# One more weight place and fewer split buffers, a reordered start, and a paired last gate chunk in a streamed trunk layer

### Which function is being tuned?

```
a = rmsnorm(x, norm_mix)
hq, hf, hi, hg, aq, ak, av = split(a @ w_in)          # 7 x 1024 columns
y = concat(hgrn2(hq, hf, hi, hg), chunk_attention(aq, ak, av, rel_bias))
h = x + y @ w_out
u = causal_conv3(rmsnorm(h, norm_ffn) @ w_up) + conv_b # 2 x 5632 columns
h = h + (silu(u_gate) * u_val) @ w_down
gate = sigmoid(rmsnorm(h, norm_ple) @ w_ple_gate)
h = h + gate * (p @ w_ple_proj)
out = rmsnorm(h, final_norm)
```

### What was edited?

- The ring has 8 places in place of 7; the buffers of high parts are 4 in place of 6, so that splitting runs 3 halves ahead in place of 5.
- x's region is laid out anew. `y_hi` moves to the place of `n_hi`, so the four `stream_high(0, c)` wait for the end of the output projection. The sixth spare place comes free with the history (`HIST_AT[1] + 2`) in place of after the last value half, and is used until U6 in place of U2.
- At the start 13 matmuls of ones run first; no squares stand between the first window tiles; the norm's sum comes one half later, as narrow matmuls, and the row of factors is made from a diagonal (`norm_rows`) in place of a 512-wide square root and reciprocal. The constants come through SyncE's queue.
- The last gate chunk is done in pairs as the other chunks are, with its upper half copied and added, and its two raw halves move from 4 and 5 to 0 and 2.
- Taps, gating and turns of h stand some halves later.

```
-RING = 7
+RING = 8
-NHIGH = 6
+NHIGH = 4
 AHEAD = NHIGH - 1
...
-WHOLE = {..., ("G", 2, 6), ("G", 3, 4), ("G", 3, 5)}
+WHOLE = {..., ("G", 2, 6), ("G", 3, 0), ("G", 3, 2)}
...
-        H_TURN[LAST[_kind, _c] + (3 if _c < DC - 1 else 2)] = (_r, _c)
+        H_TURN[LAST[_kind, _c] + (2 if _c == DC - 1 else (3, 7)[_r])] = (_r, _c)
...
-FIRST_FREE += [REC_AT[1] + 3] * 2 + [HIST_AT[1] + 2] * 3 + [LAST["V", 3] + 4]
-LAST_HELD = [HALVES] * (RING + PAIRS) + [LAST["U", 0]] * 2 + [HALVES] * 2 + [LAST["U", 14], LAST["U", 2]]
+FIRST_FREE += [REC_AT[1] + 3] * 2 + [HIST_AT[1] + 2] * 4
+LAST_HELD = [HALVES] * (RING + PAIRS) + [LAST["U", 0]] * 2 + [HALVES] * 2 + [LAST["U", 14], LAST["U", 6]]
...
             def stream_high(r, c):
                 act.wait_ge(nf_ready, DC * r + c + 1)
+                if r == 0:
+                    act.wait_ge(half_done, LAST["O", DC - 1] + 1)
...
-                if m in EARLY_SQ:
-                    square(EARLY_SQ[m])
-            for m in range(len(EARLY_SQ), 8):
+            for m in range(KT):
+                if m % 4 == 0 and m < 12:
+                    high(4 + m // 4)
                 square(m)
-            high(4)
...
-            nc.vector.reciprocal(rstd[:], root[:]).then_inc(rstd_ready, 1)
+            for j in range(ST):
+                inst = nc.vector.tensor_scalar(diag[:, j * P:(j + 1) * P], ident[:], tok_rstd[:, j:j + 1], None, ALU.mult)
...
-                    if n == LAST["U", j] + 7:
+                    if n == LAST["U", j] + 9:
                         tap_last(j)
...
             def window_norm():
                 pe.wait_ge(sq_added, KT - 1)
-                nc.tensor.matmul(bank[7][:], ones[:], sq_sum[:], start=True, stop=True)
...
+            def norm_rows():
+                pe.wait_ge(diag_ready, 1)
+                for j in range(ST):
+                    mm = nc.tensor.matmul(bank[7][:, j * P:(j + 1) * P], ones[:], diag[:, j * P:(j + 1) * P],
+                                          start=True, stop=True)
+                mm.then_inc(rows_done, 1)
...
-                    elif i < DC - 1:
-                        mm = paired_columns(n, k, bank[4 + i], n_both, KT, (n_ready, DC) if i == 0 else None)
+                    if n in SPLITS:
+                        mm = paired_columns(n, k, bank[4 + i], n_both, KT, ready)
                     else:
-                        mm = own_columns(n, k, bank[4 + i][0:OWN, :], n_both[:, :, 0:OWN], n_both[:, :, OWN:], 0, OWN, KT)
+                        mm = whole_columns(n, k, bank[4 + i], n_both, ready)
...
+            for _ in range(WARM):
+                nc.tensor.matmul(bank[7][:, 0:P], ones[:], ones[:], start=True, stop=True)
             first_tiles(0)
```

More of the change, by code:

```diff
@@ L57 @@
 SQUARES = 6
-EARLY_SQ = {4: 0, 6: 1, 8: 2, 10: 3, 12: 4}
-RING = 7
+WARM = 13
+NORM_AT = 5
+RING = 8
 PAIRS = KT // 2
@@ L103 @@
 HALVES = len(OF)
-WHOLE = {("G", 0, 5), ("G", 1, 5), ("G", 2, 3), ("G", 2, 6), ("G", 3, 4), ("G", 3, 5)}
+WHOLE = {("G", 0, 5), ("G", 1, 5), ("G", 2, 3), ("G", 2, 6), ("G", 3, 0), ("G", 3, 2)}
 SPLIT_HALVES = [_n for _n in range(HALVES) if OF[_n] not in WHOLE]
@@ L128 @@
     SC_AT.append(max([LAST["K", _h] + 2, AQ_T[_h // GH] + 1] + [x + 2 for x in SC_AT[-1:]]))
-    KEYS_AT.append(max([LAST["K", _h] + 1] + [x + 1 for x in SC_AT[_h - 2:_h - 1] if _h >= 2]))
+    KEYS_AT.append(max([LAST["K", _h] + 1, NORM_AT + 4] + [x + 1 for x in SC_AT[_h - 2:_h - 1] if _h >= 2]))
     PT_AT.append(max([step_after(SC_AT[-1], 3.5)] + [x + 1 for x in PT_AT[-1:]]))
@@ L253, in build @@
         cursor[0] = window_at
+        y_hi = put("y_hi", [P, KT, T], F32R)
+        assert cursor[0] <= window_end
+        cursor[0] = window_at
         gain_row = put("gain_row", [P, D // 2])
@@ L273, in build @@
         sq_sum = put("sq_sum", [P, S])
+        cursor[0] = score_at + 2 * 4 * S
+        diag = put("diag", [P, S])
         cursor[0] = score_at
@@ L288, in build @@
         k_sig = put("k_sig", [P, S])
-        root = put("root", [P, S])
         o_gate, o_sq, o_rs = k_sig, f_sig, f_pre
@@ L311, in build @@
         cursor[0] = bias_at
-        qg = [put(f"qg{g}", [P, S]) for g in range(2)]
-        kg = [put(f"kg{g}", [P, S]) for g in range(2)]
-        fg = [put(f"fg{g}", [P, 1024]) for g in range(2)]
+        qg, kg, fg = {}, {}, {}
+        for g in (1, 0):
+            qg[g], kg[g], fg[g] = put(f"qg{g}", [P, S]), put(f"kg{g}", [P, S]), put(f"fg{g}", [P, 1024])
         assert cursor[0] <= bias_end and after_spare <= bias_end
@@ L322, in build @@
         cursor[0] = xs_at
+        aq = put("aq", [P, HEADS, T])
+        cursor[0] = after_spare
         iv = put("iv", [P, ST, S])
         gate = put("gate", [P, HEADS, T])
+        assert cursor[0] >= xs_at
         prob_t = put("prob_t", [P, HEADS, ST, T])
-        hist_at = cursor[0]
         k_hist = [put(f"k_hist{g}", [P, GH, HIST]) for g in range(2)]
         assert cursor[0] <= xs_end
-        cursor[0] = xs_at
-        aq = put("aq", [P, HEADS, T])
         cursor[0] = xs_end - 4 * UW
         spare.append(put_unit("spare4"))
[L334 to L337, removed]
+        cursor[0] = xs_end - 2 * 4 * UW
         spare.append(put_unit("spare5"))
-        cursor[0] = xs_end - 2 * 4 * UW - 4 * KT * T - 4 * S
+        cursor[0] -= 4 * UW + 4 * S
         first_h_sq = put("first_h_sq", [P, S])
@@ L347, in build @@
         h = put("h", [P, D])
+        assert cursor[0] <= xs_end - 2 * 4 * UW - 4 * S
         rows_at = cursor[0]
@@ L385, in build @@
         const_in = sem("const_in")
+        eye_in = sem("eye_in")
         h_in = sem("h_in")
@@ L394, in build @@
         root_ready = sem("root_ready")
+        tok_ready = sem("tok_ready")
+        diag_ready = sem("diag_ready")
+        rows_done = sem("rows_done")
         rstd_ready = sem("rstd_ready")
@@ L519, in _ @@
             for u in range(2, HALVES // 2):
+                if u == RING:
+                    sp.dma_start(ident[:], eye).then_inc(eye_in, 16)
+                    sp.dma_start(lbl[:], lb_logits).then_inc(const_in, 16)
+                    sp.dma_start(hgn[:], hg_gain).then_inc(const_in, 16)
+                    sp.dma_start(flag[:], halo_flag).then_inc(const_in, 16)
+                    sp.dma_start(mask[:], masks).then_inc(const_in, 16)
+                    sp.dma_start(p_own[:], pT).then_inc(const_in, 16)
+                    sp.dma_start(bias[0:T], bias_rows).then_inc(const_in, 16)
+                    sp.dma_start(conv_c[:], conv).then_inc(const_in, 16)
                 if before[u] is not None:
                     sp.wait_ge(half_done, 2 * before[u] + 2)
-                elif slot_of[u] == PLACES - 1:
-                    sp.wait_ge(y_att, 2)
                 elif slot_of[u] >= RING + PAIRS + 2:
@@ L600, in copy_own @@
                 if i == 0:
-                    act.wait_ge(rstd_ready, 1)
+                    act.wait_ge(tok_ready, 1)
                 if i >= 2:
@@ L736, in sigmoid_gate @@
                 sig = g_sig[c % 2][0:OWN, :]
[L737 to L744, removed]
+                act.wait_ge(gate_summed, c + 1)
+                nc.scalar.activation(sig, sig, ACT.Sigmoid, scale=h_rstd[0:OWN, 1:2]).then_inc(gs_ready, 1)
             act.dma_start(gain[:], gains).then_inc(gain_in, 16)
@@ L764, in _ @@
                     high(3)
-                if m in EARLY_SQ:
-                    square(EARLY_SQ[m])
-            for m in range(len(EARLY_SQ), 8):
+            for m in range(KT):
+                if m % 4 == 0 and m < 12:
+                    high(4 + m // 4)
                 square(m)
-            high(4)
[L770 to L783, removed]
+            high(7)
+            high(8)
+            high(9)
             act.wait_ge(ms_done, 1)
-            nc.scalar.activation(root[:], bank[7][:], ACT.Sqrt, bias=eps[:], scale=1.0 / D)
             nc.scalar.activation(tok_root[:, 0:ST], bank[6][:, 0:2 * ST].rearrange("p (j two) -> p j two", two=2)[:, :, 0],
@@ L798, in _ @@
                         copy_own(i, kind, c)
-                for c in range(DC - 1):
+                for c in range(DC):
                     if n == LAST["G", c] + 1:
                         upper_gate(c)
-                if n - 2 in H_TURN:
-                    stream_high(*H_TURN[n - 2])
-                if 6 < n + AHEAD < HALVES and n > 1 and n + AHEAD in SPLITS:
+                for at, (r, c) in H_TURN.items():
+                    if n == (at + 2 if r else max(at + 2, LAST["O", DC - 1] + 1)):
+                        stream_high(r, c)
+                if n == NORM_AT + 3:
+                    act.wait_ge(rows_done, 1)
+                    nc.scalar.activation(rstd[:], bank[7][:], ACT.Copy).then_inc(rstd_ready, 1)
+                if 9 < n + AHEAD < HALVES and n + AHEAD in SPLITS:
                     high(n + AHEAD)
@@ L847, in _ @@
                         copy_u(j)
-                    if n == LAST["U", j] + 7:
+                    if n == LAST["U", j] + 9:
                         tap_last(j)
```

(62 more changed lines are left out.)

### What does the profiler show before the change?

How to read it: one execution, slowest core, us unless ns; L and a number is a source line. 1 busy time by engine, 2 the same in 40 slices (tenths; PEclk the granted TensorE clock), 3 DMA queues, 4 the chain that set the end, 5 groups by cost and what they waited for, 6 DMA issues and landing times.

```text
span 962.6 us, 10854 instructions; the slowest of 8 cores (960.1 to 962.6 us)
## 1 busy us (share of the span) xinstructions
PE 913.6 (95%) x4102; PEld 625.5 (65%) x4102; DVE 671.6 (70%) x760; ACT 571.8 (59%) x747; POOL 93.5 (10%) x76
## 2 busy tenths in 40 slices
PE   5899999999999999999999999999999998998886
PEld 4776677777888888888865555555555554454442
DVE  4887556565663433222479889999999999999875
ACT  5754555555222222211467888888888887977765
POOL 0000000000000000000000033333333332000001
PEclk9999999999999999999999999999999999989998
DMA  9994556554222253375499999999999999999992
GB/s 271 311 277 175 176 174 215 184 213 154 71 82 88 88 175 114 149 253 184 178 322 330 332 319 347 342 342 328 342 340 334 338 339 346 332 341 342 341 334 93
DMA packets 35662, 241.00 MB, mean 250 GB/s; under 512 B 4502, under 2 KB 4886, under 8 KB 7446
## 3 DMA queue, kind: packets, MB, share of 16 engines
q1 hardware_dynamic: 34000, 237.26, 72.5%
q10 hardware_dynamic: 1610, 3.06, 1.3%
HBM read 239.77 MB, written 0.52 MB: 250 GB/s over the span
## 4 chain that ended last, share of the span: by engine, by line
PE 56%; DVE 28%; ACT 6%; DMA 5%; issue 3%; SPq 1%; ACTq 0%; DVEq 0%
DVE ring_lo L892 21%; PE bank L1287 6%; PE bank L1289 6%; PE bank L1288 6%; PE bank L1301 5%; PE bank L1302 5%; PE bank L1303 5%; PE bank L1249 5%; PE bank L1251 5%; PE bank L1250 5%; DMA ring<-in_weights 4%; DVE spare_lo L892 3%; ACT w_hi L585 3%; ACT tap L712 2%; DMA xs<-in_x 1%
## 5 line engine op out<-in xcount | busy, mean ns | idle before, releaser
L892 DVE TENSOR_TENSOR ring_lo<-ring,w_hi 128x1024 fp32r<-128x1024 f32 x380 | 463.1, 1258 | 171.9 <-ACT w_hi L585 170.7
L585 ACT ACTIVATE w_hi<-ring 128x1024 fp32r<-128x1024 f32 x380 | 384.0, 1056 | 217.7 <-PE bank L1289 103.4
L1301 PE MATMUL bank<-w_hi,n_hi 128*66 128x512 f32 x352 | 139.0, 395 | 0.5 <-DVE n_lo L1098 0.5
L1302 PE MATMUL bank<-w_hi,n_lo 128*66 128x512 f32 x352 | 138.3, 393 | 0.0
L1303 PE MATMUL bank<-ring_lo,n_hi 128*66 128x512 f32 x296 | 116.5, 393 | 0.0
L552 POOL TENSOR_TENSOR tap<-tap,tap 128x256 f32<-128x256 f32 x22 | 36.3, 1652 | 686.8 <-DVE tap L1108 686.8
L1287 PE MATMUL bank<-w_hi,a_hi 128*128 128x512 f32 x256 | 101.4, 396 | 0.0
L1288 PE MATMUL bank<-w_hi,a_lo 128*128 128x512 f32 x256 | 99.6, 389 | 0.0
L1249 PE MATMUL bank<-a_hi,w_hi 128*128 128x512 f32 x224 | 89.8, 401 | 1.3 <-DVE ring_lo L892 1.3
L892 DVE TENSOR_TENSOR spare_lo<-spare,w_hi 128x1024 fp32r<-128x1024 f32 x56 | 68.5, 1240 | 28.0 <-ACT w_hi L585 28.0
L1251 PE MATMUL bank<-a_hi,ring_lo 128*128 128x512 f32 x224 | 87.4, 390 | 0.0
(11 more groups left out here) (213 smaller groups left out, 1172.6 us busy)
## 6 DMA issues: line engine op xcount, KB each, us to landing
ring<-in_weights SPq DMA_DIRECT2D x191, 1024.0 KB, 13.3
spare<-in_weights SPq DMA_DIRECT2D x28, 1024.0 KB, 11.4
xs<-in_x SPq DMA_DIRECT2D x8, 512.0 KB, 12.7
ring<-in_weights SPq DMA_DIRECT2D x4, 512.0 KB, 21.1
bias<-in_bias ACTq DMA_DIRECT2D x1, 1056.0 KB
ring<-in_weights SPq DMA_DIRECT2D x4, 256.0 KB, 8.2
h<-in_x_own ACTq DMA_DIRECT2D x1, 528.0 KB
gain_row<-in_gain_rows ACTq DMA_DIRECT2D x1, 512.0 KB, 9.6
```

The source lines that it names most:

```text
L585: nc.scalar.activation(high_part(n), raw(n), ACT.Copy).then_inc(hi_ready, 1)
L892: nc.vector.tensor_tensor(low_part(n), raw(n), high_part(n).bitcast(F32), ALU.subtract).then_inc(lo_ready, 1)
L1301: nc.tensor.matmul(out, x_hi[:, kt, t0:t1], hi, start=kt == 0, stop=False)
L1302: nc.tensor.matmul(out, x_lo[:, kt, t0:t1], hi, start=False, stop=False)
```

### How fast was the old version?

| what | value |
|---|---|
| median time of 3 runs | 966.87 us (966.18 to 969.25) |
| time of the profiled execution | 964.55 us |
| its span (slowest core) | 962.6 us |
| TensorE matmul busy | 913.6 us (95%) |
| VectorE busy | 671.6 us (70%) |
| ScalarE busy | 571.8 us (59%) |
| read from HBM | 239.77 MB, 250 GB/s over the span |

### What was predicted before the run?

The weight stream was taken to bound the kernel from about 480 us on, so units loaded ahead count. Terms 3.07 + 1.5 + 1.5 + 1.5 - 1 = 6.6 us gave 960.3 us, between 955.5 and 967.

### Faster or slower?

The kernel now needs 0.67% less time.

The changed kernel takes 960.96 us (median of 4 runs, 960.23 to 962.24) against 966.52 us before. That is 5.6 us faster by the medians (a ratio of 0.9942), inside the forecast range; the ratio on record, which is not that of the two medians, is 0.9933, with a 95% interval of 0.9919 to 0.9946, or 6.5 us. The profiled execution took 960.23 us.

A forecast was written before the change was run, and what follows sets the result against it.

The forecast's parts named there:

- the sum: Whole kernel: 3.07 + 1.5 + 1.5 + 1.5 - 1 = 6.6 us gained.
- The stream bounds the kernel from 480 us on: From about 480 us: DMA share jumps from 0.37 to 1.00, stays near 1.00 at about 341 GB/s.
- the eighth ring place: When the weight stream becomes full: one more unit loaded ahead, 3.07 us gained.
- the sixth spare: Around 550 us: place free earlier and used longer, up to one more unit ahead, counted as half, 1.5 us.
- The start: Kernel start: 512-wide matmul of ones goes, squares no longer hold first tiles back, narrow matmuls come in; 1.5 us gained.
- charge: Between O and U: TensorE's wait for four high parts, and shorter split buffers, mostly taken up by the stream; 1 us lost.
- The last gate chunk: Kernel end: raw halves move away, four matmuls not six, against a copy and an add of some 0.7 us each; 1.5 us gained.
- TensorE starving with splits only 3 halves ahead: First 480 us and down stage: 1% more would give 974 us; slower by over 0.3% had chance 0.11.

### Why was the prediction right, and where its terms were off?

The forecast was 960.3 us and the kernel takes 960.96 us, against 966.52 us before. The main cause is the one it named: two more places let weights be loaded further ahead when the weight stream becomes full. With both places taken back, and all else of the change kept, the ratio to the kernel before was 0.9987 in place of 0.9933 (0.9945 on another chip): some four fifths of the gain were gone. That the sum, 6.6 us, came so near is partly luck: the second place was counted some 0.7 us too low, the end of the kernel 1.3 us too high, and the change's later taps and turns had no term.

**The stream bounds the kernel from 480 us on: right in the main.** The DMA share is 0.34 at 470 to 480 us and 1.01 in the next 10 us. But for a dip at 500 to 520 us (0.84 and 0.95) it stays near 1.00; from 760 to 900 us the weights come at 339 GB/s, so that a unit of 1.05 MB takes about 3.1 us. The Trainium skill, "DMA: Bandwidth & Descriptors", section "Where 436 GB/s comes from", puts the bound of loads from HBM at about 358 GB/s for one core; the trace agrees to within 6%. With the share that near to full, an earlier end needs earlier loads.

**The places, counted as 3.07 us for the eighth ring place and 1.5 us for the sixth spare: right, and the spare was sized too low.** Times of landings are medians of the 8 cores. A unit in the middle of the up stage landed at 606.16 us before and at 600.60 us after (599.84 and 600.28 us on two other chips). With the eighth ring place undone alone it landed at 603.65 us, with both places undone at 605.82 us: 3.05 to 3.81 us for the one, 2.17 us for the other. Together they are at least 5.2 of the 5.6 us by which that load came earlier. The times go the same way, with less of it for the ring place: the ratio to the kernel before is 0.9933 and 0.9945 for the changed kernel, 0.9959 without the ring place (1.4 to 2.5 us), and 0.9987 without both (a further 2.7 us), with the new start and the new last chunk still in.

**The start, counted as 1.5 us: about right for TensorE, little of it in the time.** The value stage ends 2.1 us earlier; with the old start put back in the changed kernel it ended 0.9 to 1.8 us later than in the traces with the new one, so not all of the 2.1 us is shown to be the start's. But the high parts of the normed rows now share a place with the rounded mixer output and wait for the end of the output projection, where TensorE waits 2.1 us for the low part made from the first of them, in place of 0.5 before; at the end of the first of the up columns' chunks it is 1.1 us ahead, on another chip 0.4. With the place unshared that wait fell to 0.4 us. With the old start the ratio was 0.9948, not to be told from the changed kernel's, and the middle load landed 0.5 to 1.2 us later. The forecast charged 1 us for that wait and for the shorter split buffers together, so start and charge come out at 0.5 us; the wait alone is 1.6 us longer, and what the shorter split buffers cost was not tried alone.

**The last gate chunk, counted as 1.5 us: the step that failed.** A gain of 1.5 us after a copy and an add of 0.7 us each means 2.9 us won by the matmuls. Four matmuls in place of six and raw halves away from the end won 2.2 us: the last matmul ends 4.72 us behind the last landing in place of 6.91. The price behind it was sized too low. From the last matmul to the end it takes 10.80 us in place of 8.79. Net, 0.2 us are left of 1.5. With the old last chunk put back alone the two were 6.87 and 8.78 us, and the ratio, 0.9941, did not differ measurably from the changed kernel's. The copy and the add were sized about right (0.6 and 0.7 us); what had no term is the copy's place in ScalarE's list. On the slowest core the last matmul ended at 947.67 us, and the copy began only about 0.7 us later, because it stands behind the square of chunk 2 in ScalarE's list (its read of the sum ran from 948.30 to 948.49 us), and that square had waited for VectorE's h of chunk 2 until 947.74 us. The sigmoid ended at 950.44 us, 2.8 us behind the matmul. Before, the last matmul ended at 953.47 us, and the sigmoid ran from 953.50 to 954.18 us.

**TensorE starving with splits only 3 halves ahead, the strongest way to a slower kernel: no loss is seen.** Medians of one half are 5.465 and 5.467 us in the key stage, 5.499 and 5.499 in the value stage, 1.386 and 1.388 in the up stage, 1.133 and 1.140 in the down stage, before and after, and the down stage as a whole takes 118.7 us in both. (The forecast's 974 us for this case does not follow from its own 1%: of 480 us and a down stage of 119 that is 6.0 us, or about 973.) From the middle of the up stage to the last landing the gain stays near 5 us (5.6 at 606 us, 4.7 at the end), so the earlier loads were used.

**Taps, gating and turns of h some halves later: no term in the forecast, and they did move TensorE.** Of TensorE's waits on the slowest core (total, times, longest) the kernel before has

```profile
PE bank L1485 <- DVE h L1054: 9.7, 4, 3.4
PE bank L1316 <- DVE ring_lo L892: 6.8, 11, 1.6
PE bank L1502 <- ACT u_tok L701: 5.8, 9, 1.4
```

and the changed kernel, without the first and the third,

```profile
PE bank L1323 <- DVE ring_lo L892: 16.5, 25, 3.7
```

The up stage ends at 779.4 us in place of 784.9. This could pass for the cause of the gain. But it stays with both places taken back: there the up stage ended at 780.3 us, and yet the last weights landed at 945.27 us, only 0.9 us before those of the kernel before (946.21). TensorE works far behind the stream in that stage: the unit for chunk 10 of the up columns lands at 600.6 us, while TensorE is at chunk 6. From the down stage on, against the 9.7 us won at the turns stand more waits for low parts (16.5 us in place of 6.8).

**Where the rest of the lead went.** At 480 to 520 us the loads were further ahead than at the end: the unit that landed at 518.63 us before landed at 510.15 us after, 8.5 us earlier. By 544 us it was 5.5 us. In between the DMA share fell to 0.84 and 0.95: the places were full again, now some 40 us earlier than before. By this reading, which no run tests by itself, the lead that lasts is what the places hold when TensorE crosses from the output projection into the up stage.

### What carries over to other kernels?

When a stream becomes full in the middle of a kernel and stays full, count the buffers that are loaded at that moment: each costs or saves about one transfer at the stream's rate (3.05 to 3.8 us at a load in mid-stream here, for a transfer of 3.07; the slowest core's time showed 1.4 to 2.5). Time won on an engine reaches the end only if it lets loads start earlier and no later wait takes it: 4.5 us won in the up stage brought the last weights 0.9 us earlier, as the stream was full by then. A dip in the DMA share behind that moment says that places are still short; that one more would pay again was not tried. At the end of a kernel, price a new step by where it stands in its engine's list: the copy and the add took 1.2 us on the chain, but 2.0 us were lost.

### What did the runs show of the hardware that was not expected?

In a kernel with 7 ring places and `y_hi` in a place of its own, every buffer behind the shared window lies 4,224 bytes further than with the place shared. With that, and nothing else changed up to the output projection, TensorE ran slower at the same granted clock of 1.00, the full 2.4 GHz. A half took 5.583 us in place of 5.469 in the key stage and 5.585 in place of 5.499 in the value stage (medians; the changed kernel on the same chip as the moved one has 5.469 and 5.499), which made V end 5.6 us later. The groups of matmuls from 60 to 480 us (count, busy, mean ns of one, idle) show it in each of the six largest, by 4 or 5 ns; two of them here. With 7 ring places alone:

```profile
L1294 PE MATMUL bank<-w_hi,a_hi 128*128 128x512 f32 x256 | 101.4, 396 | 0.0
L1256 PE MATMUL bank<-a_hi,w_hi 128*128 128x512 f32 x203 | 81.4, 401 | 0.0
```

With the buffers moved:

```profile
L1288 PE MATMUL bank<-w_hi,a_hi 128*128 128x512 f32 x251 | 100.4, 400 | 0.0
L1250 PE MATMUL bank<-a_hi,w_hi 128*128 128x512 f32 x203 | 82.3, 405 | 0.0
```

Which buffer's address matters, and how, was not tried. A layout edit of a kernel that is bound by matmuls should be timed on its own.

The 13 warming matmuls ahead of the first tiles showed no gain: the first tiles' last half ends at 34.34 to 35.16 us in six traces of kernels that have them, at 34.43 us before and at 34.58 us with the old start put back (medians of the cores). In the first 20 us the granted clock of the slowest core was 0.83 to 0.91 with them, part of it at the lower level, and 1.00 in the two traces without.
